# The first block's expert gate and up matmuls as two 64-column halves

### What is the reference?

```python
def hier_moe(h, w_rg, b_rg, w_re, b_re, w_gate, w_up, w_down):
    ...
    y = jnp.zeros_like(h)
    for e in range(N_EXPERTS):
        hid = jax.nn.silu(h @ w_gate[e]) * (h @ w_up[e])
        y = y + gates[..., e:e + 1] * (hid @ w_down[e])
    return y
```

### What was edited?

Each matmul of `half`, which wrote 128 partitions of its bank from 128 weight columns, becomes two. The first has weight columns 0 to 63 of the group and writes partitions 0 to 63, the second columns 64 to 127 and partitions 64 to 127. Both read the same moving tile. HD is 64.

```diff
                     for m in range(FF // P):
                         for c in range(KD):
-                            w = c * 2 * FF + (n + m) * P
-                            ins = pe.matmul(bank[b % 2][:, m * S:(m + 1) * S], w1[b][:, w:w + P],
-                                            xT[b % 2][:, c * S:(c + 1) * S], start=(c == 0), stop=(c == KD - 1))
+                            for g in range(2):
+                                w = c * 2 * FF + (n + m) * P + g * HD
+                                ins = pe.matmul(bank[b % 2][g * HD:(g + 1) * HD, m * S:(m + 1) * S], w1[b][:, w:w + HD],
+                                                xT[b % 2][:, c * S:(c + 1) * S], start=(c == 0), stop=(c == KD - 1))
                     ins.then_inc(signal, 1)
```

### What did one profiled run look like?

How to read it: one execution, slowest core, us unless ns; L and a number is a source line. 1 busy time by engine, 2 the same in 40 slices (tenths; PEclk the granted TensorE clock), 3 DMA queues, 4 the chain that set the end, 5 groups by cost and what they waited for, 6 DMA issues and landing times. The chain is left out here.

```text
span 1503.8 us, 20161 instructions
## 1 busy us (share of the span) xinstructions
PE 1288.5 (86%) x7568; PEld 1030.9 (69%) x7568; DVE 703.1 (47%) x1271; ACT 462.1 (31%) x1011; POOL 421.1 (28%) x358
## 2 busy tenths in 40 slices
PE   7997789949999439899999999999888948999782
PEld 6776467839999329778989978788676844554440
DVE  5797773634343474763762636673124351111112
ACT  4542343223233144443242243433222311111110
POOL 5355211211010205312423324134323302332213
PEclk9999779959999769999999999999989968999996
DMA  7300350169996422301221303322113489999995
GB/s 265 112 0 1 129 208 31 42 245 379 373 387 249 131 88 77 113 1 32 87 71 71 112 30 112 115 64 77 56 58 115 184 356 364 418 419 419 419 385 184
DMA packets 65285, 262.33 MB, mean 174 GB/s; under 512 B 8456, under 2 KB 18312, under 8 KB 52384
## 3 DMA queue, kind: packets, MB, share of 16 engines
q1 hardware_dynamic: 54176, 233.73, 40.5%
q0 software_dynamic: 9216, 21.00, 4.0%
q10 hardware_dynamic: 1792, 6.29, 1.2%
HBM read 242.04 MB, written 29.43 MB: 181 GB/s over the span
## 5 line engine op out<-in xcount | busy, mean ns | idle before, releaser
L1703 POOL TENSOR_TENSOR block_w_lo<-block_w,block_w_hi 128x512 fp32r<-128x512 f32 x96 | 130.4, 1361 | 219.8 <-ACT block_w_hi L1681 219.8
L241 PE MATMUL dil_bank<-block_w_hi,xT_hi 128*128 128x512 f32 x288 | 116.8, 406 | 4.3 <-PEq L830 4.3
L2380 PE MATMUL e_gu<-e_w,e_xT 128*64 128x256 f32 x896 | 105.8, 390 | 15.3 <-DMA e_w<-in_gu 14.6
L1681 ACT ACTIVATE block_w_hi<-block_w 128x512 fp32r<-128x512 f32 x96 | 60.4, 631 | 182.9 <-PE dil_bank L243 117.5
L242 PE MATMUL dil_bank<-block_w_lo,xT_hi 128*128 128x512 f32 x288 | 115.0, 399 | 0.0
L243 PE MATMUL dil_bank<-block_w_hi,xT_lo 128*128 128x512 f32 x288 | 114.9, 399 | 0.0
L2380 PEld LDWEIGHTS e_gu<-e_w,e_xT 128*64 128x64 f32 x896 | 63.9, 140 | 48.9 <-DMA e_w<-in_gu 16.5
L241 PEld LDWEIGHTS dil_bank<-block_w_hi,xT_hi 128*128 128x128 f32 x288 | 77.6, 269 | 8.8 <-issue 4.7
L242 PEld LDWEIGHTS dil_bank<-block_w_lo,xT_hi 128*128 128x128 f32 x288 | 77.8, 270 | 4.0
L243 PEld LDWEIGHTS dil_bank<-block_w_hi,xT_lo 128*128 128x128 f32 x288 | 77.6, 269 | 4.3
L2442 DVE TENSOR_TENSOR e_prod<-e_sg,e_gu 128x128 f32<-128x128 f32 x32 | 9.2, 287 | 140.4 <-ACT e_sg L2473 140.4
(11 more groups left out here) (506 smaller groups left out, 3116.1 us busy)
## 6 DMA issues: line engine op xcount, KB each, us to landing
e_w<-in_gu SPq DMA_DIRECT2D x44, 2048.0 KB, 18.0
e_w<-in_dn SPq DMA_DIRECT2D x48, 1024.0 KB, 19.9
block_w<-in_w_dil SPq DMA_DIRECT2D x9, 2048.0 KB, 8.1
block_w<-in_w_out SPq DMA_DIRECT2D x4, 2048.0 KB, 9.0
block_w<-in_w_gates SPq DMA_DIRECT2D x4, 2048.0 KB, 9.0
w_t<-in_w_in_t SPq DMA_DIRECT2D x12, 512.0 KB, 3.5
slot_rows<-blank SPq DMA_DIRECT2D x12, 512.0 KB, 6.3
slot_rows<-e_y ACTq DMA_DIRECT2D x16, 384.0 KB, 8.9
```

Source lines behind the costliest of these rows:

```text
L241: pe.matmul(out, lhs[0], rhs[0], start=first, stop=False)
L1681: act.activation(wh[:, j % RING, 0:width[i]], k.w[:, slot, c, 0:width[i]], ACT.Copy).then_inc(hi_ready, 1)
L1703: pool.tensor_tensor(wl[:, j % RING, 0:width[i]], k.w[:, (q0 + i) % 2, c, 0:width[i]], wh[:, j % RING, 0:width[i]].bitcast(F32), ALU.subtr ...
L2380: ins = pe.matmul(gubank[t % 2][g * S:(g + 1) * S, 0:2 * FG], xT[t % 2][:, turned_at(c):turned_at(c) + S], w1_piece(slot.of[t], w, 2 * FG) ...
```

### How fast was the old version?

| | |
|---|---|
| time, median of 3 | 1508.91 us |
| span of the profiled execution | 1503.8 us |
| PE (TensorE matmul) busy | 1288.5 us, 86% |
| PEld (TensorE weight load) busy | 1030.9 us, 69% |
| gate matmuls, L2106, 512 records of 96 moving columns | 62.3 us busy |
| up matmuls, L2106, 512 records | 59.3 us busy |
| their weight loads, 128 columns each | 60.9 and 59.5 us busy |
| idle time of PE before L2106 | 0.7 us |

### Faster or slower?

The edit saved 0.88% of the run time.

| | before | after |
|---|---|---|
| time, median of 5 runs each | 1508.91 us (1503.54 to 1511.78) | 1494.92 us (1493.78 to 1500.18) |
| span of the profiled execution | 1503.8 us | 1493.1 us |
| first gate record to start of the last down record | 334.7 to 506.7, 172.0 us | 334.1 to 491.4, 157.3 us |
| PE busy over the span | 1288.5 us | 1272.7 us |

The ratio is 0.9912 (95% interval 0.9892 to 0.9932), so about 13 us less. The stage of the first block's experts, which the third row of the table measures, is 14.7 us shorter; it begins 0.6 us earlier and ends 15.3 us earlier. In these two profiles the second block's expert stage begins 12.1 us earlier (1248.6 and 1236.5 us), and the two spans differ by 10.7 us. The runs of one kernel scatter by several microseconds, so I give the few microseconds lost behind the stage no cause of their own.

What follows compares the result with a forecast made beforehand. TensorE was taken as the limit in the first block's experts; of 25 us saved there, weight transfers let 18 to 20 us through. Sum: 1508.9 - 18 = 1491 us, range 1484 to 1509.

Steps and rivals of the forecast that it cites:

- The price of a pair: First block's experts: two narrow records, working side by side, take 90 ns where one wide record takes about 115 ns.
- The reason for the old spacing: First block's experts: the 115 ns between wide records is set by their 128-column weight loads, not the 96 moving columns.
- TensorE time saved: First block's experts, gate and up halves: 25 ns on each of 1,024 records, 25 us of TensorE time.
- The cap by the transfers: First block's expert stage: last weights land near 477 us regardless, so it ends only 18 to 20 us earlier.
- The way to a slower kernel: First block's experts: narrow loads run in turn, 130 ns a pair, stage 15 us longer, 1524 us; chance of slower 0.13.

### Why was the prediction right, and where its sum was off?

**Main cause.** The kernel became 13 us faster (ratio 0.9912) because TensorE set the pace of the first block's experts, and two 64-column records in the two halves of the array (a pair) cost 84 ns together, where one record of 128 weight columns (a wide record) cost 111 ns. The stage of these experts, from its first gate record to the start of its last down record, handles 16 tiles of 96 token rows, each with 64 such records in a gate half and an up half. It took 172.0 us before and 157.3 us after. TensorE alone would have given 25 us: with weight transfers cut to small ones the stage took 147.3 us with the change and 172.2 us without. With the real transfers nine of the 16 gate halves waited for weights, 9.1 us in all, as the DMA engines, fully busy from 350 to 470 us (shares of 0.99 to 1.02), could not bring them that fast.

**The price of a pair: right in kind, a bit high.** The prediction read from overlapping records of the second block that the halves work side by side and loads overlap too, and took 90 ns for a pair against 115 ns for a wide record. Measured are 84 and 111 ns, from the start of an up half to that of the next gate half; the 115 ns came from a row of loads, the first of which starts early. The same narrow matmuls ordered one column half after the other took 82 ns for each single record, as much as a whole pair inside a half, and made the stage 45.8 us longer than before the change. So side-by-side work is the whole gain. The Trainium skill, "TensorEngine Tiling (Array Packing)", section "Tiling Modes", says that different tiles, by which it means parts of the array, can do weight loads and matmuls in parallel. The traces of these two orders agree: 82 ns for a pair, 82 ns for a single record.

**The reason for the old spacing: borne out, not isolated.** The prediction put the spacing of the wide records down to their 128-column loads, not to the 96 moving columns. With 64 weight columns and the same 96 moving columns a single record took 82 ns instead of 111 ns. So the moving columns did not set the old spacing, and the number of weight columns did; that it acts through the load is not shown by itself. The Trainium skill, "TensorE: Matmul & The Clock Gate", section "LDWEIGHTS (loading the stationary operand)", gives a load as columns / 1.2 ns, an estimate of 107 ns for 128 columns. The measured spacing of 111 ns is 4 ns above it.

**TensorE time saved: 25 us, measured 24.9 us.** That the two agree to 0.1 us is partly luck. The errors of the pair (90 for 84 ns) and of the wide record (115 for 111 ns) nearly cancelled, and the prediction had no term for the switches between narrow and wide matmuls, to which I put down what was lost again: a tile's two halves alone saved 2 x 0.85 = 1.70 us, but the tile went from 10.55 to about 9.0 us, some 1.55 us less. With only the gate half changed, the way from the start of a wide up half to the next gate half grew from 3.54 to 3.63 us. The Trainium skill, "TensorEngine Tiling (Array Packing)", section "Tiling Modes", says that a change of mode drains TensorE. Those 0.09 us are in line with it.

**The cap by the transfers: right as a mechanism, mis-sized.** The prediction let the last weights land near 477 us whatever TensorE does, and 18 to 20 us of the 25 us come through. The stage gained 14.7 us. The term that was off is this cap: it cost 10.0 us, not 5 to 7 us. The sum was too kind in two places. From the start of the last gate half to that of the last down record it is 12.4 us even now (479.0 to 491.4 us), so weights at 477 us would have ended the stage at 489.4 us, 17.3 us earlier than before and not 18 to 20. And the last gate half began 2.0 us later than 477 us. Its weights landed at 478.2 us, 1.7 us later than before the change, and it followed a tile that had itself waited for weights until 469.9 us. What pushed the last transfers back was not isolated; stores of results now come earlier and so share the DMA engines with the last weights, and one of them is 384 KB, about 1 us at the 374 to 385 GB/s of these stretches (an estimate).

**The way to a slower kernel did not come.** Narrow loads one after the other at 130 ns for a pair would have made the stage 15 us longer; a pair took 84 ns.

**What the cap looks like in the ring.** The weights come through a ring of four slots. The transfer into a slot is issued when the up half of four tiles before is done, three tiles ahead of its use. The median times from issue to landing of the gate and up weights, in us at the end of each line, were before, with only the gate half changed, and after:

```profile
e_w<-in_gu SPq DMA_DIRECT2D x14, 2048.0 KB, 17.5
e_w<-in_gu SPq DMA_DIRECT2D x14, 2048.0 KB, 22.4
e_w<-in_gu SPq DMA_DIRECT2D x14, 2048.0 KB, 29.8
```

Before, the three tiles took 3 x 10.55 = 31.7 us, against 17.5 us. With only the gate half changed it was 3 x 9.92 = 29.8 us against 22.4 us: still some lead, and no wait. After the full change three tiles would take 3 x 9.0 = 27.0 us, less than the 29.8 us, and the tiles settled at the pace of the transfers, about 10.3 us (gate halves at 387.38 and 469.94 us are eight tiles apart). The first tiles lived on the lead and ran at 9.0 us; nine later ones waited. That is why the gate half alone gave 10.0 us of stage and the up half only 4.7 us more. The old tile of 10.55 us was only a little slower than this pace, so most of the gain was paid out of the lead: 16 tiles at 10.3 us instead of 10.55 us would be only some 4 of the 14.7 us (an estimate). With only the gate half changed, too, a tile of 9.92 us is faster than the pace, and its transfers took longer and longer, 19.0 us for the one issued at 345.6 us and 25.9 us for the one at 444.8 us. By this, the gain for each tile would shrink with many more tiles than 16; no run here has more.

### What carries over to other kernels?

When a float32 matmul has 128 weight columns and fewer moving columns than that (96 here, the only shape tried), its load may set the pace; two halves of 64 weight columns in the two partition halves of the bank can then be cheaper, but only if neighbours in the stream alternate between the halves. Before counting the gain of a faster engine, compare how long a transfer takes from issue to landing with the time between issue and use, since a lead that looks safe shrinks with every faster tile. A change of half the work tells whether the gain is capped: here 10.0 us for one half and 4.7 us for the other, which without the cap would have brought 14.7 us.

### What did the runs show of the hardware?

The small transfers were the surprise: with the DMA share down from 1.0 to 0.22 the wide matmuls and the stage kept their time to 0.2 us, so full DMA engines took nothing from TensorE's own pace here. And single records of 64 weight and 96 moving columns, one column half after the other, followed each other every 82 ns, while pairs in the two halves also came every 82 ns: the second record of a pair added less than 1 ns.
